# 32 groups of zero matmuls, at stepped operand addresses, put at the head of a two-block transformer kernel

**Trace summary.** How to read it: one execution, slowest core, us unless ns; L and a number is a source line. 1 busy time by engine, 2 the same in 40 slices (tenths; PEclk the granted TensorE clock), 3 DMA queues, 4 the chain that set the end, 5 groups by cost and what they waited for, 6 DMA issues and landing times.

```text
span 1360.2 us, 23084 instructions
## 1 busy us (share of the span) xinstructions
PE 1321.0 (97%) x9022; PEld 1205.8 (89%) x9022; DVE 942.9 (69%) x1369; ACT 769.3 (57%) x1153; POOL 211.7 (16%) x165
## 2 busy tenths in 40 slices
PE   9999999999999999999999999999999999999997
PEld 8999989889998999988999899989998778777876
DVE  6555565476566555566598885775766899999996
ACT  5333345575646333345655777435744677777774
POOL 1222220030001222220210342410002000202020
PEclk9999999999999999999999999999999999999999
DMA  8655544523344655544443444324455699999991
GB/s 311 210 186 183 189 161 142 185 94 112 126 147 158 206 186 182 189 146 129 163 156 125 136 146 145 102 94 155 147 170 193 233 388 362 341 366 342 362 338 44
DMA packets 73943, 263.44 MB, mean 194 GB/s; under 512 B 8320, under 2 KB 9600, under 8 KB 73728
## 3 DMA queue, kind: packets, MB, share of 16 engines
q1 hardware_dynamic: 72864, 260.39, 56.0%
q10 hardware_dynamic: 992, 1.86, 0.5%
HBM read 261.17 MB, written 1.05 MB: 193 GB/s over the span
## 4 chain that ended last, share of the span: by engine, by line
PE 75%; DVE 7%; ACT 2%; issue 1%; POOL 0%; DVEq 0%; ACTq 0%
PE bank L562 22%; PE bank L564 21%; PE bank L563 21%; DVE sb_wlo L519 3%; PE bank L2820 1%; PE bank L2795 1%; ACT sb_Uh L637 1%; DVE sb_wlo L506 1%; PE bank L654 1%; PE bank L2877 1%; ACT sb_whi L514 0%; PE bank L907 0%; PE bank L2704 0%; PE bank L2713 0%; PE bank L1314 0%
## 5 line engine op out<-in xcount | busy, mean ns | idle before, releaser
L506 DVE TENSOR_TENSOR sb_wlo<-sb_raw,sb_whi 128x1024 fp32r<-128x1024 f32 (+2 forms) x304 | 384.7, 1310 | 165.5 <-ACT sb_whi L490 165.3
L490 ACT ACTIVATE sb_whi<-sb_raw 128x1024 fp32r<-128x1024 f32 (+3 forms) x308 | 302.0, 1031 | 227.8 <-PE bank L564 222.3
L562 PE MATMUL bank<-sb_Uh,sb_whi 128*128 128x256 f32 x1216 | 350.7, 288 | 6.5 <-DVE sb_wlo L506 3.8
L563 PE MATMUL bank<-sb_Ul,sb_whi 128*128 128x256 f32 x1216 | 346.0, 285 | 0.0
L564 PE MATMUL bank<-sb_Uh,sb_wlo 128*128 128x256 f32 x1216 | 345.8, 284 | 0.0
L562 PEld LDWEIGHTS bank<-sb_Uh,sb_whi 128*128 128x128 f32 x1216 | 235.0, 193 | 12.9 <-issue 6.2
L563 PEld LDWEIGHTS bank<-sb_Ul,sb_whi 128*128 128x128 f32 x1216 | 235.2, 193 | 1.1 <-issue 0.2
L564 PEld LDWEIGHTS bank<-sb_Uh,sb_wlo 128*128 128x128 f32 x1216 | 235.2, 193 | 0.0
L562 PE MATMUL bank<-sb_whi,sb_Uh 128*128 128x256 f32 (+3 forms) x560 | 161.9, 289 | 7.1 <-DVE sb_Ul L646 5.3
L563 PE MATMUL bank<-sb_wlo,sb_Uh 128*128 128x256 f32 (+3 forms) x560 | 159.1, 284 | 0.0
L564 PE MATMUL bank<-sb_whi,sb_Ul 128*128 128x256 f32 (+3 forms) x560 | 159.0, 284 | 0.0
(11 more groups left out here) (409 smaller groups left out, 2249.8 us busy)
## 6 DMA issues: line engine op xcount, KB each, us to landing
sb_raw<-in_slabs SPq DMA_DIRECT2D x162, 512.0 KB, 4.6
sb_raw<-in_ffn_in SPq DMA_DIRECT2D x88, 512.0 KB, 4.5
sb_raw<-in_moe_in SPq DMA_DIRECT2D x50, 512.0 KB, 5.5
sb_raw<-in_ffn_out SPq DMA_DIRECT2D x44, 512.0 KB, 4.0
sb_raw<-in_moe_out SPq DMA_DIRECT2D x26, 512.0 KB, 5.6
sb_deep_free<-in_moe_in SPq DMA_DIRECT2D x16, 512.0 KB, 5.6
sb_deep_uh<-in_moe_in SPq DMA_DIRECT2D x16, 512.0 KB, 5.1
sb_deep_ul<-in_moe_in SPq DMA_DIRECT2D x16, 512.0 KB, 5.7
```

The source lines that it names most:

```text
L490: nc.scalar.activation(whi[:, i % NSLOT, c], raw[:, i % NSLOT, c], ACT.Copy).then_inc(S("hi_done"), 1)
L506: nc.vector.tensor_tensor(wlo[:, i % NSLOT, c], raw[:, i % NSLOT, c], whi[:, i % NSLOT, c].bitcast(F32), ALU.subtract).then_inc(S("lo_done ...
L562: pe.matmul(o, lh, rh, start=start, stop=False, skip_group_check=True)
L563: pe.matmul(o, lh, rl, start=False, stop=False, skip_group_check=True)
```

**Timings so far.**

- time, median of 2 runs: 1359.8 us (1359.27 to 1360.33)
- profiled execution, its own time (span): 1360.2 us
- instructions: 23084
- TensorE matmul busy: 1321.0 us (97%), 9022 matmuls
- TensorE weight load busy: 1205.8 us (89%)
- VectorE busy: 942.9 us (69%)
- ScalarE busy: 769.3 us (57%)
- GpSimd busy: 211.7 us (16%)
- mean granted TensorE clock: 0.989 of full speed
- HBM, mean over the span: 193 GB/s

**Task.**

```python
def rms_norm(x, g):
    xf = x.astype(jnp.float32)
    r = lax.rsqrt(jnp.mean(xf * xf, axis=-1, keepdims=True) + NORM_EPS)
    return (xf * r).astype(x.dtype) * g

def swiglu(u, w_in, w_out):
    a, b = jnp.split(u @ w_in, 2, axis=-1)
    return (jax.nn.silu(a) * b) @ w_out

h = h + FFN_RES_WEIGHT * swiglu(rms_norm(h, ffn1_norm[i]), ffn1_w_in[i], ffn1_w_out[i])
...
x = first_block(...)
return second_block(x, ...)
```

**Change tried.** VectorE zeroes one more tile, `plain`, of 128 x 4096 float32r values, right behind the first. Ahead of it 24 columns are reserved. TensorE then runs 16 groups of 8 x 3 matmuls with 256 moving columns, and 16 groups of 5 x 3 matmuls with 512, all on `plain` and into bank 3, between the 16 zero matmuls of before and the wait for `ident`. Within each 16 the moving operand's start moves by 4 columns (16 bytes) per group, from 0 to 60 columns. That makes 384 matmuls with 256 columns and 240 with 512. The addresses of `plain` are given out again to later tiles.

```diff
+        with ExitStack() as pa:
+            sb("ahead_of_plain", [P, 24], F32, pa)
+            plain = sb("plain", [P, 4096], F32R, pa)
         with ExitStack() as p1:
...
+        def turns(n, n_cols, w, x, banks=(3, 3)):
+
+            for j in range(n):
+                for k, (dw, dx) in enumerate(((w[0], x[0]), (w[0], x[1]), (w[1], x[0]))):
+                    pe.matmul(bank[banks[k % 2]][:, 0:n_cols], plain[:, dw:dw + P], plain[:, dx:dx + n_cols], start=j == 0 and k < 2,
+                              stop=j == n - 1, skip_group_check=True)
+
+        def placed_turns():
+            pe.wait_ge(*reach("plain_zeroed", 1))
+            W, X_ = 0, 1024
+            for d in range(0, 64, 4):
+                turns(8, T, (W, W + 512), (X_ + d, X_ + 1024 + d))
+            for d in range(0, 64, 4):
+                turns(5, 512, (W, W + 512), (X_ + d, X_ + 1024 + d))
...
             dve.memset(zero[:, :].bitcast(F32), 0.0).then_inc(S("zeroed"), 1)
+            dve.memset(plain[:, :].bitcast(F32), 0.0).then_inc(S("plain_zeroed"), 1)
...
             pe.wait_ge(*reach("zeroed", 1))
             idle_turns(16, 3)
+            placed_turns()
             pe.wait_ge(*reach("ld_ident", 16))
             pe_norm("n1")
             idle_turns(4, 3)
```

**Predicted.** The prediction took TensorE, busy 97% of the span, to bound the kernel. To 1359.8 us it added about 101 us of new matmuls (46 + 55) and took off 1 us at the head, giving 1460 us, range 1451 to 1468.

**Effect.** Slower: a run takes 7.2% more time than it did.

The changed kernel takes 1460.4 us (median of 2 runs, 1459.85 to 1460.91) against 1359.8 us. The ratio is 1.072, with a 95% interval of 1.069 to 1.075. 100.6 us were added.

The account below looks back on a forecast made before the run.

Parts of the forecast that it names:

- Nothing else can hide them: TensorE's head: no real TensorE work can pass the new matmuls, so nearly their whole length is added; loads running ahead bring nothing.
- The pace from rows of real products: New matmuls: distances between starts give 0.120 us per 256 columns and 0.23 us per 512, 46 + 55, about 101 us.
- One column per cycle of 2.4 GHz: New matmuls: at this pace the added part would be 92 us and the time 1451 us.
- Recorded durations: New matmuls: their length goes by the distance between starts, not by these; no size given.
- The effect of the addresses: New matmuls: address steps change the pace by a few per cent at most; some groups slower by a fifth, about 1470 us.
- The zeroing is unseen: Head: zeroing `plain` takes about 3.8 us and ends near 5.2 us, before the 16 zero matmuls do.
- One microsecond comes back at the head: Transposes to first product, 4.0 us: waits for input and splitting are done early, so 1 us comes off.
- the sum ended at the head: Whole kernel: 1359.8 + 101 - 1 = 1460 us, with no further term for what follows the head.
- the 1.1% of lost clock: TensorE's loss of clock, 15 us; its vanishing counted only within the strongest way to end not slower.
- a far-off way to a faster kernel: TensorE: later idle (39 us) and clock loss vanish, zero matmuls at two thirds distance: about 1372 us; chances 0.01 faster, 0.01 within 2%.

**Why the prediction held, and which step of it did not.**

The forecast was 1460 us (1451 to 1468), and 1460.4 us was measured. The main cause is shown: the 384 + 240 zero matmuls stand in TensorE's program order ahead of all real work and hold it for 101.0 us (7.38 to 108.42 us). Without them, with the zeroing of their tile kept, the time is not distinguishable from that of the kernel before (ratio 1.0011, interval 0.9994 to 1.0027). When they were made shorter the time followed, in one run each: with the moving columns halved they held TensorE for 71.2 us and added 71.7 us; with the stationary columns cut to 64 as well they held it for 51.1 us and added 48.2.

**Nothing else can hide them.** The forecast said that the other engines could not use the time. They did not: ScalarE waited 99.1 us for the transposes, and HBM fell to 1 and 0 GB/s in the second and third of 40 slices. From 20 to 30 us nothing at all was loaded.

**The pace from rows of real products.** The forecast took 0.120 us for 256 moving columns and 0.23 us for 512, from starts in the first feed-forward block, and got 46 + 55 = 101 us. Measured were 117.9 and 232.3 ns, 45.3 and 55.8 us, which make 101.0 us before rounding. The first was 2% too high and the second 1% too low. One column per cycle of 2.4 GHz would have made 92 us. Recorded durations (mean 324 ns) would have made 202 us, twice the truth, since matmuls overlap. The Trainium skill, "TensorE: Matmul & The Clock Gate", section "Back-to-back issue gap", states for an isolated matmul, and not for a stream of weight loads and matmuls as this one, the columns divided by 2.4 GHz plus 2.5 ns, which is 109 and 216 ns. Every group here was slower (113.3 to 120.0 and 229.6 to 234.9 ns), and the measurement decides.

**The effect of the addresses.** The forecast allowed a few per cent. The groups differ in how far the moving operand's start is stepped. The sixteen groups of 256 columns spread by 6% (113.3 to 120.0 ns), those of 512 by 2%. It is a true effect of that step: with all groups put at 112 bytes every one of 256 columns behind the first went at 113.3 ns (the first at 115.5), and with all at 96 bytes at 120.0 ns. It mattered little to the sum, because the steps average over it: the two extremes hold TensorE for 99.0 and 102.1 us. The Trainium skill, "SBUF — State Buffer", section "Who interferes with whom", gives TensorE two independent read ports, one for the moving operand and one for the weights, and confines contention to the port pair that VectorE and GpSimd share. Here, with no other engine at work from 20 us on, the moving operand's start moved the pace by 6%, and with 64 stationary columns in place of 128 the fastest start was another one (144 bytes in place of 112). This suggests that the two reads are not wholly independent in time. It is not shown: the stationary operand's start never moved, and where the two would meet stays open.

**The zeroing is unseen.** Forecast to end near 5.2 us, it ended at 5.67 us (it began 0.8 us after the first one ended), before the 16 zero matmuls did.

**One microsecond comes back at the head.** The forecast took 1 us off, for waits between the transposes and the first product that would be over early. From the first transpose to the first product 4.02 us passed before and 3.25 us after, so 0.8 us came back there. Another 0.3 us is of a kind that it had not named: the first new matmul started at 7.38 us, where the first transpose had started at 7.71. Together they make 1.1 us: of the 101.04 us that TensorE was held, 99.94 us arrived at the first product.

**The step that missed: the sum ended at the head.** The forecast added the 101 us, took 1 us off, and let the rest of the kernel run as before. In the trace two terms of one and three microseconds act behind it, with opposite signs. At the end of the first feed-forward block GpSimd's copy began just behind VectorE's subtraction instead of just ahead of it and took 2.20 us in place of 1.29, and TensorE waited 1.66 us in place of 0.34: the delay grew by 1.1 us. The kernel with the zeroing alone shows the same long copy, so it is not the new matmuls that turned this order. And in the state-space part the profile before was granted a clock of 0.53 in a stretch of 7 us (35 matmuls), the profile after 1.00 (61 matmuls), which took 3.1 us off its span. The forecast had counted the 1.1% of lost clock only as a far-off way to a faster kernel. Such dips come and go between executions of one kernel: ten runs of the kernel with the zeroing alone ran from 1357.9 to 1366.2 us, with mean clocks from 0.993 to 0.984. The two runs of the kernel before that stand beside the change had a median of 1359.8 us, and 13 later runs of it one of 1361.9 us, against which the change would have added 98.5 us. That the median came within 0.4 us of the forecast is therefore partly luck; the 101 us are not.

**What to carry to other kernels.**

Cost work that is added on a saturated in-order engine by the distance between starts in a row of the same shape, times its count, and add it whole. Here that was right within 2% for each of the two shapes. Don't cut a matmul's moving columns so far that its weight load takes longer than they do: with 128 stationary columns, 128 moving columns cost 112 ns and 256 cost 118, so twice the columns are nearly free. A difference of 3 us in 1400 is to be read from the stretch in the trace and not from single times.
